# A weight slot whose low half lands in place: four slots for three, and ScalarE one unit further ahead

## The edit

`SLOTS` goes from 3 to 4, and `raw` and `wlo` of a slot share one piece of memory: the load lands where the low half will be written in place. So the load of unit u waits until TensorE has used unit u-4, where before it waited for the low split of unit u-3. ScalarE's rounding of u waits only for the landing, and one more `hi()` ahead of the first stage puts all its roundings one unit earlier in its order; VectorE's order of splits stays as it was. The three loops of four rounds (in the MLP and both FFNs) are written out on every engine.

```diff
-SLOTS = 3
+SLOTS = 4
...
-        raw = [sb(f"raw{i}", [P, UNIT]) for i in range(SLOTS)]
+        with ExitStack() as landing:
+            raw = [landing.enter_context(nc.sbuf_tensor(f"raw{i}", [P, UNIT], F32)) for i in range(SLOTS)]
+        wlo = [sb(f"wlo{i}", [P, UNIT], F32R) for i in range(SLOTS)]
         whi = [sb(f"whi{i}", [P, UNIT], F32R) for i in range(SLOTS)]
-        wlo = [sb(f"wlo{i}", [P, UNIT], F32R) for i in range(SLOTS)]
...
-            def load(u, src=None, rounds=0):
-
-                ap, kt, n = units[u]
+            for u, (src, kt, n) in enumerate(units):
                 if u >= SLOTS:
-                    sp.wait_ge(lo_split, rounds + u - SLOTS + 1)
-                sp.dma_start(view(raw[u % SLOTS], kt, n), ap if src is None else src).then_inc(landed[u % SLOTS], 16)
+                    sp.wait_ge(unit_used, u - SLOTS + 1)
+                sp.dma_start(view(raw[u % SLOTS], kt, n), src).then_inc(landed[u % SLOTS], 16)
...
-            def split(u, rounds=0):
+            def split(u):
 
                 _, kt, n = units[u]
-                act.wait_ge(landed[u % SLOTS], rounds * 32 + 16 * (u // SLOTS + 1))
-                if u >= SLOTS:
-                    act.wait_ge(unit_used, rounds * 6 + u - SLOTS + 1)
+                act.wait_ge(landed[u % SLOTS], 16 * (u // SLOTS + 1))
                 A(whi[u % SLOTS][:, 0:kt * n], raw[u % SLOTS][:, 0:kt * n], ACT.Copy).then_inc(hi_split, 1)
...
             hi()
             xT_parts("h1", h_hi)
+            hi()
             hi()
...
             hi()
-            assert nxt[0] == mlp0 + 5, (nxt[0], mlp0)
-            with act.Fori(0, 4) as i:
-                for c in range(6):
-                    split(mlp0 + 3 + c + 2, i)
-                    if c % 2 == 0:
-                        mlp_group(2 + c // 2, i)
-            nxt[0] += 24
-            for g in (14, 15):
+            for g in range(2, MLP_GROUPS):
                 hi()
                 mlp_group(g)
                 hi()
```

More of the change, by code:

```diff
@@ L276, in plan @@
     p.transposes("h3", 4, (4, 5, 6, 7))
-    p.mlp = {"unit": len(p.units), "drain": list(p.drains)}
     def mlp_up(g):
@@ L334, in plan @@
     p.sums("so", [("so", 3, c) for c in range(2)], (6, 7, 4, 5))
-    p.ffn = []
     def ffn(layer, name):
         p.transposes(name, 4, (4, 5, 6, 7))
-        p.ffn.append({"unit": len(p.units), "drain": list(p.drains)})
         up, down = w["ffn_up_2"][layer], w["ffn_down_2"][layer]
@@ L559, in build @@
         n_units = len(units)
-        mlp0 = plan_.mlp["unit"]
         @block.sync
@@ L866, in _, with mlp_group @@
             xT_parts("h3", h_hi)
-            def mlp_group(g, i=0):
+            def mlp_group(g):
                 key = ("up", g)
-                act.wait_ge(unit_used, i * 6 + at[key] + 1)
-                b = bank[g % 3]
+                b = wait_bank(act, key)
                 A(up_r[g % 3], pair(b), ACT.Relu).then_inc(drained[g % 3], 1)
-                act.wait_ge(drained[g % 3], i + use[key][1] + 1)
+                wait_drained(act, key)
                 A(up_s[g % 3], up_r[g % 3], ACT.Square).then_inc(up_sq, 1)
-                act.wait_ge(up_sq, i * 3 + g + 1)
+                act.wait_ge(up_sq, g + 1)
                 A(r_hi[:, 2 * (g % 3):2 * (g % 3) + 2, :], up_s[g % 3], ACT.Copy).then_inc(x_hi, 1)
@@ L965, in _, with ffn_first @@
                     xs_copy(7)
-            def ffn_first(layer, g, x, i=0):
+            def ffn_first(layer, g, x):
                 p_ = g % 2
                 key = ("fu", layer, g, x)
-                act.wait_ge(unit_used, i * 6 + at[key] + 1)
+                b = wait_bank(act, key)
                 if x == 0 and g >= 2:
-                    act.wait_ge(f_lo, i * 2 + 11 * layer + g - 1)
-                b = bank[use[key][0]]
+                    act.wait_ge(f_lo, 11 * layer + g - 1)
                 for ct in range(2):
@@ L978, in ffn_first, with ffn_silu, ffn_part @@
                     wcol, bcol = 128 + 132 * layer + 88 + tile, 392 + 44 * layer + tile
-                    A(fcv[p_][x][:, ct, :], b[:, T * ct:T * ct + T], ACT.Identity, scale=pv[:, bass.ds(i * 4 + wcol, 1)],
-                      bias=pv[:, bass.ds(i * 4 + bcol, 1)])
+                    A(fcv[p_][x][:, ct, :], b[:, T * ct:T * ct + T], ACT.Identity, scale=pv[:, wcol:wcol + 1],
+                      bias=pv[:, bcol:bcol + 1])
                 A(fpad[p_][x][:, :, 2:2 + T], pair(b), ACT.Copy).then_inc(drained[use[key][0]], 1)
-            def ffn_silu(layer, g, i=0):
-                act.wait_ge(f_conv, i * 4 + 22 * layer + 2 * g + 1)
+            def ffn_silu(layer, g):
+                act.wait_ge(f_conv, 22 * layer + 2 * g + 1)
                 A(fcv[g % 2][0], fcv[g % 2][0], ACT.Silu).then_inc(f_silu, 1)
-            def ffn_part(layer, g, i=0):
-                act.wait_ge(f_prod, i * 2 + 11 * layer + g + 1)
+            def ffn_part(layer, g):
+                act.wait_ge(f_prod, 11 * layer + g + 1)
                 A(r_hi[:, 2 * (g % 2):2 * (g % 2) + 2, :], fcv[g % 2][0], ACT.Copy).then_inc(x_hi, 1)
@@ L992, in ffn @@
                 nc.scalar.preload_act_table_set("silu_and_others")
-                base = plan_.ffn[layer]["unit"]
-                for g in range(2):
+                for g in range(FFN_GROUPS):
                     for x in range(2):
@@ L998, in ffn @@
                     ffn_silu(layer, g)
-                    if g == 1:
+                    if g:
                         hi()
                     ffn_part(layer, g)
[L1002 to L1019, removed]
                 hi()
@@ L1094, in chain, with split @@
                 dve.wait_ge(dve_step, steps[0])
-            def split(u, lift=0):
+            def split(u):
                 _, kt, n = units[u]
-                dve.wait_ge(hi_split, lift + u + 1)
+                dve.wait_ge(hi_split, u + 1)
                 s = u % SLOTS
@@ L1426, in _, with mlp_part @@
             mlp_parts = parts[0]
-            def mlp_part(g, i=0):
+            def mlp_part(g):
                 s = slice(2 * (g % 3), 2 * (g % 3) + 2)
-                dve.wait_ge(x_hi, i * 3 + mlp_parts + g + 1)
+                dve.wait_ge(x_hi, mlp_parts + g + 1)
                 V.tensor_tensor(r_lo[:, s, :], up_s[g % 3], r_hi[:, s, :].bitcast(F32), ALU.subtract).then_inc(up_lo, 1)
@@ L1596, in _, with ffn_taps @@
             layer_norm(lambda c, t: ("so", c, t), (1, 2), (0, 3))
-            def ffn_taps(layer, g, x, i=0):
+            def ffn_taps(layer, g, x):
                 key = ("fu", layer, g, x)
-                dve.wait_ge(done(key), i + use[key][1] + 1)
+                wait_drained(dve, key)
                 for tap in (1, 0):
@@ L1606, in ffn_taps, with ffn_prod, ffn_part @@
                         y = fcv[g % 2][x][:, ct, :]
-                        ins = V.scalar_tensor_tensor(y, fpad[g % 2][x][:, ct, tap:tap + T], pv[:, bass.ds(i * 4 + wcol, 1)], y, ALU.mult, ALU.add)
+                        ins = V.scalar_tensor_tensor(y, fpad[g % 2][x][:, ct, tap:tap + T], pv[:, wcol:wcol + 1], y, ALU.mult, ALU.add)
                     if tap:
                         ins.then_inc(f_tap, 1)
-                        dve.wait_ge(f_tap, i * 4 + 22 * layer + 2 * g + x + 1)
+                        dve.wait_ge(f_tap, 22 * layer + 2 * g + x + 1)
                 ins.then_inc(f_conv, 1)
-            def ffn_prod(layer, g, i=0):
-                dve.wait_ge(f_silu, i * 2 + 11 * layer + g + 1)
-                dve.wait_ge(f_conv, i * 4 + 22 * layer + 2 * g + 2)
+            def ffn_prod(layer, g):
+                dve.wait_ge(f_silu, 11 * layer + g + 1)
+                dve.wait_ge(f_conv, 22 * layer + 2 * g + 2)
                 V.tensor_tensor(fcv[g % 2][0], fcv[g % 2][0], fcv[g % 2][1], ALU.mult).then_inc(f_prod, 1)
-            def ffn_part(layer, g, base, i=0):
+            def ffn_part(layer, g, base):
                 s = slice(2 * (g % 2), 2 * (g % 2) + 2)
-                dve.wait_ge(x_hi, i * 2 + base + g + 1)
+                dve.wait_ge(x_hi, base + g + 1)
                 V.tensor_tensor(r_lo[:, s, :], fcv[g % 2][0], r_hi[:, s, :].bitcast(F32), ALU.subtract).then_inc(f_lo, 1)
             def ffn(layer):
-                first, base = plan_.ffn[layer]["unit"], parts[0]
-                for g in range(2):
+                base = parts[0]
+                for g in range(FFN_GROUPS):
                     for x in range(2):
@@ L1768, in three, with weights, b_unit @@
                 return M(o, a_lo, b_hi, start=False, stop=stop_)
-            def weights(u, i=0):
+            def weights(u):
                 _, kt, n = units[u]
-                pe.wait_ge(lo_split, i * 6 + u + 1)
+                pe.wait_ge(lo_split, u + 1)
                 return view(whi[u % SLOTS], kt, n), view(wlo[u % SLOTS], kt, n), kt, n
-            def b_unit(u, x_hi_, x_lo_, outs, tile0=0, i=0, ready=None):
-                w_hi, w_lo, kt, n = weights(u, i)
+            def b_unit(u, x_hi_, x_lo_, outs, tile0=0, ready=None):
```

(65 more changed lines are left out.)

## What the kernel has to compute

```python
# first block
h = rmsnorm(x);  proj = h @ w_in                  # 1024 x 8192
conv_out, sb_out, ret_out = short_conv(...), stick_breaking_attention(sq, sk, sv), retention(rq, rk, rv, rg)
x = x + sum(sigmoid(gates + b) * (branches @ w_branch)) @ w_o
x = x + memory_attention(rmsnorm(x), rmsnorm(mem), w_xq, w_xkv, w_xo)
x = rmsnorm(x + square(relu(rmsnorm(x) @ w_up)) @ w_down)
# second block, two layers: ssd_mixer, then mla_attention
for i in range(2):
    mix = (ssd_mixer, mla_attention)[i](h)        # h @ in_proj, conv, silu, chunked scan, out_proj / latents, softmax
    h = layer_norm(ALPHA * h + mix)
    u = causal_depthwise_conv(h @ ffn_up[i])
    g, val = split(u);  h = layer_norm(ALPHA * h + (silu(g) * val) @ ffn_down[i])
```

## Baseline

| what | value |
| --- | --- |
| median time | 1376.37 us |
| profiled execution: its own time, its span | 1374.58 us, 1372.8 us |
| PE, DVE, ACT busy | 95%, 65%, 49% |
| chain that ended last: PE, DVE, ACT | 86%, 8%, 3% |
| DVE waits for ACT's rounding (`wlo` <- ACT `whi`) | 174.0 us, 97 times |
| ACT's rounding waits for PE (`whi` <- PE) | 121.7 us, 65 times |
| ACT's rounding waits for a load (`whi` <- DMA) | 18.8 us, 5 times |
| largest waits of PE | 13.1 us for DVE L1172 and 13.0 us for DVE L1211, both at stage ends |
| heads of the SSD mixer | about 705 to 845 us: PE busy 134.54 of 140 us |

### Profiler output for the unedited kernel

The page is one execution under the profiler, slowest core; times in us unless marked ns, Lnnn a source line. Parts: engine busy times, 40 slices in busy tenths (PEclk is TensorE's granted clock), DMA queues, the critical chain, the costliest instruction groups (busy, mean ns, idle before and its releaser), DMA issues.

```text
span 1372.8 us, 21056 instructions
## 1 busy us (share of the span) xinstructions
PE 1303.6 (95%) x8527; PEld 1185.0 (86%) x8527; DVE 890.5 (65%) x1167; ACT 675.9 (49%) x828; POOL 53.1 (4%) x64
## 2 busy tenths in 40 slices
PE   6999999999989999989999997999998988999997
PEld 6878999998869999989987776999997966899996
DVE  5666757874464444477876767766667646766666
ACT  3654434435434455546764443555553453555552
POOL 4000000110000000000000001000001000000000
PEclk9999999999999999999999999999999999899999
DMA  9734456565325555555543224655553522355550
GB/s 323 246 122 125 149 189 196 188 201 183 123 92 184 187 186 194 162 180 176 171 147 119 95 92 134 206 185 187 187 187 107 187 92 93 123 195 188 186 190 36
DMA packets 155447, 223.53 MB, mean 163 GB/s; under 512 B 4989, under 2 KB 117345, under 8 KB 155120
## 3 DMA queue, kind: packets, MB, share of 16 engines
q1 hardware_dynamic: 151936, 210.38, 46.9%
q0 software_dynamic: 3152, 11.56, 2.5%
q10 hardware_dynamic: 288, 0.59, 0.1%
HBM read 221.47 MB, written 1.05 MB: 162 GB/s over the span
## 4 chain that ended last, share of the span: by engine, by line
PE 86%; DVE 8%; ACT 3%; issue 2%; DMA 1%; POOL 1%; DVEq 0%; SPq 0%; ACTq 0%
PE bank L1766 26%; PE bank L1767 26%; PE bank L1768 26%; DVE bn L1189 1%; DMA raw<-in_w_in 1%; DVE xn L1187 1%; DVE xn L1200 1%; POOL rstd L631 1%; DVE xn L1211 1%; DVE h_lo L1113 1%; PE bank L1829 1%; ACT h_hi L726 1%; ACT whi L717 1%; PE bank L1996 1%; PE bank L2107 1%
## 5 line engine op out<-in xcount | busy, mean ns | idle before, releaser
L1101 DVE TENSOR_TENSOR wlo<-raw,whi 128x2048 fp32r<-128x2048 f32 (+2 forms) x203 | 456.0, 2249 | 175.7 <-ACT whi L717 174.0
L1766 PE MATMUL bank<-h_hi,whi 128*128 128x256 f32 x1632 | 467.7, 287 | 10.2 <-DVE h_lo L1113 10.2
L1767 PE MATMUL bank<-h_lo,whi 128*128 128x256 f32 x1632 | 465.7, 285 | 0.0
L1768 PE MATMUL bank<-h_hi,wlo 128*128 128x256 f32 x1632 | 465.6, 285 | 0.0
L717 ACT ACTIVATE whi<-raw 128x2048 fp32r<-128x2048 f32 (+2 forms) x203 | 382.4, 1884 | 140.6 <-PE bank L1768 121.7
L1766 PEld LDWEIGHTS bank<-h_hi,whi 128*128 128x128 f32 x1632 | 317.5, 195 | 13.5 <-issue 9.3
L1767 PEld LDWEIGHTS bank<-h_lo,whi 128*128 128x128 f32 x1632 | 317.4, 194 | 1.3
L1768 PEld LDWEIGHTS bank<-h_hi,wlo 128*128 128x128 f32 x1632 | 317.1, 194 | 0.0
L1766 PE MATMUL bank<-whi,r_hi 128*128 128x512 f32 (+1 forms) x432 | 167.2, 387 | 5.5 <-ACT arena L734 2.1
L1767 PE MATMUL bank<-wlo,r_hi 128*128 128x512 f32 (+1 forms) x432 | 166.5, 385 | 0.0
L1768 PE MATMUL bank<-whi,r_lo 128*128 128x512 f32 (+1 forms) x432 | 166.2, 385 | 0.0
(11 more groups left out here) (277 smaller groups left out, 1353.2 us busy)
## 6 DMA issues: line engine op xcount, KB each, us to landing
raw<-in_ffn_up SPq DMA_DIRECT2D x44, 1024.0 KB, 5.1
raw<-in_w_in SPq DMA_DIRECT2D x32, 1024.0 KB, 5.7
raw<-in_ssd_in_proj SPq DMA_DIRECT2D x24, 1024.0 KB, 5.3
raw<-in_ffn_down SPq DMA_DIRECT2D x22, 1024.0 KB, 5.0
raw<-in_w_up SPq DMA_DIRECT2D x16, 1024.0 KB, 5.4
raw<-in_w_down SPq DMA_DIRECT2D x16, 1024.0 KB, 4.9
raw<-in_w_xkv SPq DMA_DIRECT2D x8, 1024.0 KB, 5.5
raw<-in_ssd_out_proj SPq DMA_DIRECT2D x8, 1024.0 KB, 5.0
```

The lines of the kernel that those rows point to most:

```text
L1101: V.tensor_tensor(wlo[s][:, 0:kt * n], raw[s][:, 0:kt * n], whi[s][:, 0:kt * n].bitcast(F32), ALU.subtract).then_inc(lo_split, 1)
L1766: M(o, a_hi, b_hi, start=start, stop=False)
L1767: M(o, a_hi, b_lo, start=False, stop=False)
L1768: return M(o, a_lo, b_hi, start=False, stop=stop_)
```

## Expected

The prediction took TensorE, busy 95% of the span, to bound the kernel. Losses of 11, 4, 5, 5 and 2 us summed to 27 us; less 6 us, this gave 1397 us, range 1375 to 1415 us.

## On the chip

New time over old: 1.0354, so slower.

The changed kernel takes 1426.08 us (median, 1424.55 to 1428.18). Its ratio to the kernel before is 1.0354, with a 95% interval of 1.0334 to 1.0373: about 49 us slower. Its profiled execution has a span of 1424.0 us, against 1372.8 us.

The account below looks back on a forecast made before the run.

Parts of the forecast that it names:

- stick-breaking heads: In the eight stick-breaking heads, delay from ScalarE's late rounding, estimated by the same count as the SSD heads: 4 us.
- SSD heads: Among the SSD heads, TensorE's next row in the same bank waits about 1.1 us in ten units: 11 us.
- SSD convolutions: In the SSD convolutions, delay of the silu that comes before the next transpose: 5 us.
- stage ends: At the ends of the kernel's stages, delay from the later rounding: 2 us.
- the 6 us taken off: Subtracted from the 27 us sum, since VectorE no longer waits for the rounding and some delays will overlap.
- More slots have no wait of TensorE to remove: Whole kernel: TensorE is busy 95% of the span, and its waits have no weight split among them.
- ScalarE stands still for a whole landing of 5.0 to 5.7 us, then rounds for 1.91 us: Before rounding u+3, ScalarE waits 5.0 to 5.7 us for a load starting once u-1 is used; rounding takes 1.91 us.
- In the plain loops the delay hides: In the plain MLPs, where a unit takes about 6.4 us, a delay of about 1 us hides behind other banks.
- Latents: In the short units of the latents, delay from the later rounding: 5 us.
- The other way out: Delays all stay inside slack; chains at stage ends and heads shorten by some 5 us: 1371 us; faster by over 0.2%: 0.14.

## Looking back

### Why the prediction was wrong

The prediction was 1397 us with 1375 to 1415 us; the kernel took 1426.08 us. The direction and the mechanism held, and the size did not: the loss was put at 21 us and is 49 us. What failed is the sum. Three of its terms were too small (the stick-breaking heads most of all, 4 us for 13.9 us, then the SSD heads, 11 for 16.0, and the SSD convolutions, 5 for 8.9), the 2 us for stage ends stood for 7.7 us of all other stretches, the 6 us taken off were not there, and no term stood for matmuls that take longer once TensorE has waited.

The main cause of the measured loss is that ScalarE, which works in order, stands still for the landing of a unit ahead of its own results (571.7 us of idle time ahead of its roundings, where it was 140.6 us), and that TensorE in turn waits for those results (93.6 us of waits, where it was 58.8 us). The unit it rounds there is three ahead of the present one, and its load can only start when the unit before the present one has been used. This is shown by three runs of the changed kernel. With the rounding put back to two ahead it took 1376.9 us; with the rounding three ahead but its load one unit earlier it took 1376.84 us; with the loads as late as ever, but the rounding placed behind the work for the heads in two stages, it took 1399.54 us. The ratios to the kernel before are, in this order, 0.9993 (0.9978 to 1.0009), 0.9989 (0.9972 to 1.0006) and 1.0172 (1.0149 to 1.0194).

Point by point, with what was lost in a stretch counted as what the same matmuls start later in the changed kernel's trace, 51.2 us in all:

- *More slots have no wait of TensorE to remove.* Right. Without the wait for the landing, four or five slots bring the time of before, no less.
- *ScalarE stands still for a whole landing of 5.0 to 5.7 us, then rounds for 1.91 us.* Right in when the rounding starts: in a unit of the SSD heads the load was issued at 795.36 and the rounding began at 800.41. ScalarE was not idle for all of it, since it still had earlier results to work on: it stood still for 2.04 us in this unit, and for 571.7 us in 185 waits in all, 3.1 us each. The Trainium skill, "Trainium Architecture — The Big Picture", section "Inside one NeuronCore", says that each engine has its own instruction stream and that engines meet only through semaphores; the trace agrees, in that SyncE's issue at 795.36 and ScalarE's start at 800.41 stand in two queues, and ScalarE, idle from 798.37, does none of the later work of its queue before that rounding.
- *In the plain loops the delay hides.* Right. By how much the matmuls start later stays at 15.6 us through the loops of the MLP and at 42.1 us through those of the first FFN.
- *SSD heads: a row waits about 1.1 us, in ten units, 11 us.* The wait was well sized (1.06 us in the unit looked at), the sum was not. Six rows waited, 5.3 us in all, 4.5 us more than before. But the transposes of finished heads waited 7.2 us for a bank that an exponential had still to empty (1.1 us before), and other matmuls 2.7 us more than before. That makes 13.3 us of waits; the stretch lost 16.0 us. TensorE was also busy for 2.4 us more with the same matmuls, part of it by a short fall of the granted clock (0.60 from 741 to 745 us, after a wait of 1.5 us).
- *Stick-breaking heads: 4 us.* This is the term that was mis-sized most: it lost 13.9 us. Behind ScalarE's logarithm, which stands behind the rounding, come three instructions of VectorE, 0.56 us each, and TensorE waited for the last of them five times, 9.2 us, where it had not waited for it at all. And the sum had no term for the clock. Once TensorE waited, its granted clock fell to 0.54 over 7 us and 0.57 over 4 us, most of that time at 1.2 GHz. TensorE's busy time over the same matmuls rose from 79.4 to 83.9 us. 9.2 and 4.5 make 13.7 of the 13.9 us.
- *SSD convolutions: 5 us.* 8.9 us; four transposes waited 8.0 us for the silu that stands behind the rounding, where they had not waited. *Latents: 5 us.* 4.7 us. *Stage ends: 2 us.* All other stretches together lost 7.7 us.
- *6 us off, since VectorE no longer waits for the rounding and delays overlap.* This step failed in its reason. In the changed kernel VectorE still waited 97.6 us for the rounding, and the stretches lost 51.2 us between them, with nothing to take off. With the load one unit earlier VectorE waited only 41.0 us for the rounding, against 174.0 us, and the ratio was 0.9989 (0.9972 to 1.0006), which leaves room for a gain of 4 us at the most. A wait that costs nothing gives nothing back.
- *The other way out, that all delays stay in slack and the chains get shorter, 1371 us.* Neither half came about in the changed kernel.

The clock also stands in the whole. TensorE's busy time rose by 16.2 us for the same matmuls, and the mean granted clock went from 0.978 to 0.969. The Trainium skill, "TensorE: Matmul & The Clock Gate", section "What's actually happening", says that the clock is set by how busy TensorE has been lately. The trace agrees: in the stick-breaking stretch the clock was below 1.00 only in the kernel in which TensorE waited 9.2 us for VectorE, and was 1.00 again when the rounding stood behind the head's work. How much of the whole 49 us is clock and how much is waiting was not separated by a run. By the trace it is 34.8 us of waits and 16.2 us of longer matmuls, and not all of the latter need be the clock.

### What to carry to other kernels

When an engine that works in order is made to prepare data further ahead, ask when the transfer behind that data can start, and not only whether it is early enough for its user. A place in the order that waited only for a slot to be free may turn into one that waits for a whole landing, and then all that stands behind it is late by that. If one more landing slot doesn't fit, the preparing step can stand behind the work that others want soon. And where TensorE has no slack, a wait is to be priced with the clock that may fall after it: here 9.2 us of waits cost 13.9 us.

### What the runs showed of the hardware

- Short waits were enough for a lower clock. In the stick-breaking stretch TensorE was busy without a wait from 48 us until its first wait, of 3.3 us, which ended at 64.06. Over the 7 us from 62 to 69 us the granted clock was 0.54; TensorE was busy 4.94 us of them and did 12 matmuls where 33 had been done, so the waiting and the clock both have their part in it. The second fall, 0.57 from 103 to 107 us, came after a wait of 1.6 us that ended at 102.5. Not each such wait was followed by one: after 1.7 us at 84.1 and 1.5 us at 131.8 the clock stayed at 1.00.
- Three loops of four rounds, written out, made no difference that shows: the instruction queue moved 1.11 MB instead of 0.84 MB, and how much later the same matmuls start did not change by 0.1 us between the first and the last of these loops' rounds. The Trainium skill, "Runtime: NRT & Kernel Launch", section "Instruction fetch mechanics", says that a taken branch out of the fetched pages costs a stall of the fetch; no such stall shows on TensorE's path here, as the kernel with the rounding two ahead, in-place slots and no loops is at 0.9993 (0.9978 to 1.0009) of the kernel before, which has the loops.
- A landing of 1 MB took 4.8 to 5.9 us in the median, by weight matrix, in all five kernels, whether its load was issued early or late.
